# Storing the residual rows behind the third gather on GpSimd instead of behind the second expert's clip

## What was changed

The loop of four stores, with its wait on `x_biased` for each, moves from behind the definition of `step` to just behind `choose_up(2, 2)`, ahead of `clip_u(1)`. The waits for the stores' landing (`acc_set`) and for the zero rows (`zeros_out`) stay where they were, ahead of the loop over the steps.

```diff
             gather(2, 2, 0)
             choose_up(2, 2)
+            for t in range(NT):
+                pool.wait_ge(x_biased, 2 * t + 2)
+                pool.dma_start(acc_t[t], X[:, t, :]).then_inc(acc_set, 16)
             clip_u(1)
 
             def step(u, last=False):
@@
                 clip_u(u)
 
 
-            for t in range(NT):
-                pool.wait_ge(x_biased, 2 * t + 2)
-                pool.dma_start(acc_t[t], X[:, t, :]).then_inc(acc_set, 16)
             pool.wait_ge(zeros_out, 16)
             pool.wait_ge(acc_set, 16 * NT)
             with pool.Fori(2, E - 1) as u:
```

## The computation

```python
x = x + mixed @ w_out[l]                      # residual rows
h2 = rmsnorm(x, norm_ffn[l])
x = x + expert_ffn(h2, w_router[l], b_router[l], w_gate_up[l], b_gate_up[l], w_down[l], b_down[l])
return rmsnorm(x, norm_final)

# expert_ffn, for each block of rows xb of expert e (the tokens that chose e)
gu = xb @ w_gate_up[e] + b_gate_up[e]         # 1024 -> 2048
g, u = gu[:, 0::2], gu[:, 1::2]
g = jnp.minimum(g, SWIGLU_LIMIT)
u = jnp.clip(u, -SWIGLU_LIMIT, SWIGLU_LIMIT)
act = (u + 1.0) * (g * jax.nn.sigmoid(SWIGLU_ALPHA * g))
y = act @ w_down[e] + b_down[e]               # 1024 -> 1024
out = segment_sum(y * row_g[:, None], row_tok)   # weighted by the gate, added to its token
```

## Where the time went without the edit

| | us |
|---|---|
| time, median of 3 runs (lowest to highest) | 1556.07 (1551.97 to 1558.24) |
| time of the profiled execution / its span | 1555.94 / 1554.2 |
| TensorE / VectorE / ScalarE / GpSimd busy | 1468.9 / 1211.8 / 1024.1 / 361.2 |
| steady step of the loop (transposes of two neighbouring experts at 545.09 and 580.48 in the chain) | 35.39 |
| last bias add to `X` on VectorE (two adds, L1270): start, duration | 402.22, 1.28 |
| second expert's clip on GpSimd (L665): start, duration | 432.46, 2.12 |
| first expert's output scaled into `xy` on ScalarE (L890): start, duration | 441.23, 1.11 |
| gather's issue to landing over 30 gathers (L643): min, median, max | 8.5, 9.6, 11.3 |

### One profiled run, no edit

How to read it: one execution, slowest core, us unless ns; L and a number is a source line. 1 busy time by engine, 2 the same in 40 slices (tenths; PEclk the granted TensorE clock), 3 DMA queues, 4 the chain that set the end, 5 groups by cost and what they waited for, 6 DMA issues and landing times.

```text
span 1554.2 us, 19501 instructions
## 1 busy us (share of the span) xinstructions
PE 1468.9 (95%) x6820; PEld 1051.6 (68%) x6820; DVE 1211.8 (78%) x875; ACT 1024.1 (66%) x791; POOL 361.2 (23%) x296
## 2 busy tenths in 40 slices
PE   6998899995998999999999999999999999999983
PEld 5777777864666676667666667666676666766662
DVE  5579845538887888888888888888888888888881
ACT  4244663224676777777777777777777777777771
POOL 2060000016422222222233222222222222222212
PEclk9999999996999999999999999999999999999996
DMA  7121113554899999999999999999999999999943
GB/s 248 59 104 65 54 55 109 236 187 168 304 394 327 379 382 377 382 373 378 370 382 381 375 377 381 378 383 373 377 368 382 380 375 376 382 383 381 374 137 122
DMA packets 101454, 467.11 MB, mean 301 GB/s; under 512 B 14240, under 2 KB 14752, under 8 KB 68656
## 3 DMA queue, kind: packets, MB, share of 16 engines
q1 hardware_dynamic: 91088, 439.01, 73.4%
q0 software_dynamic: 10336, 27.70, 7.3%
HBM read 447.08 MB, written 19.60 MB: 300 GB/s over the span
## 4 chain that ended last, share of the span: by engine, by line
PE 84%; DVE 7%; DMA 3%; ACT 3%; issue 2%; POOL 1%; SPq 0%; POOLq 0%; ACTq 0%; PEldq 0%; DVEq 0%
PE ps L1344 26%; PE ps L1346 26%; PE ps L1345 26%; PE ps L1566 1%; PE ps L1583 1%; PE ps L1574 1%; DVE score L1027 1%; DVE score L1045 1%; DMA late_dram<-xy,y_tab 1%; DVE top L1043 1%; DMA late_dram<-X 1%; DVE wlo L969 1%; PE ps L1428 1%; ACT whi L745 1%; DMA xy<-h_dram,gather_tab 1%
## 5 line engine op out<-in xcount | busy, mean ns | idle before, releaser
L1216 DVE TENSOR_TENSOR lo<-raw,hi 128x2048 fp32r<-128x2048 f32 x384 | 874.3, 2290 | 177.9 <-ACT hi L860 177.8
L860 ACT ACTIVATE hi<-raw 128x2048 fp32r<-128x2048 f32 x384 | 735.8, 1916 | 203.9 <-PE ps L1346 202.8
L1344 PE MATMUL ps<-hi,xeh 128*96 128x512 f32 x1024 | 408.5, 399 | 0.0
L1346 PE MATMUL ps<-hi,xel 128*96 128x512 f32 x1024 | 403.3, 394 | 0.0
L1345 PE MATMUL ps<-lo,xeh 128*96 128x512 f32 x1024 | 403.0, 394 | 0.0
L1344 PEld LDWEIGHTS ps<-hi,xeh 128*96 128x96 f32 x1024 | 165.9, 162 | 79.5 <-DVE lo L1216 11.4
L1346 PEld LDWEIGHTS ps<-hi,xel 128*96 128x96 f32 x1024 | 166.1, 162 | 72.0
L1345 PEld LDWEIGHTS ps<-lo,xeh 128*96 128x96 f32 x1024 | 166.2, 162 | 66.9
L1344 PE MATMUL ps<-hi,aTh 128*96 128x512 f32 x512 | 205.0, 400 | 5.5 <-DVE aTl L1235 5.5
L1346 PE MATMUL ps<-hi,aTl 128*96 128x512 f32 x512 | 202.8, 396 | 0.0
L1345 PE MATMUL ps<-lo,aTh 128*96 128x512 f32 x512 | 202.7, 396 | 0.0
(11 more groups left out here) (220 smaller groups left out, 1340.1 us busy)
## 6 DMA issues: line engine op xcount, KB each, us to landing
raw<-in_w_gate_up_dram SPq DMA_DIRECT2D x256, 1024.0 KB, 7.6
raw<-in_w_down_dram SPq DMA_DIRECT2D x128, 1024.0 KB, 7.2
wraw<-in_w_in_dram SPq DMA_DIRECT2D x7, 2048.0 KB, 7.9
wraw<-in_w_out_dram SPq DMA_DIRECT2D x2, 2048.0 KB, 7.9
gates<-in_x_dram SPq DMA_DIRECT2D x4, 512.0 KB, 5.1
wraw<-in_w_attn_up_dram SPq DMA_DIRECT2D x2, 1024.0 KB, 5.1
wraw<-in_w_pool_up_dram SPq DMA_DIRECT2D x2, 1024.0 KB, 7.4
X<-in_x_dram SPq DMA_DIRECT2D x4, 512.0 KB, 5.0
```

Source lines behind the costliest of these rows:

```text
L860: s.activation(hi[:, half_of(off), :], raw[:, slot_of(off), :], ACT.Copy).then_inc(ehi_done, 1)
L1216: v_.tensor_tensor(lo[:, half_of(off), :], raw[:, slot_of(off), :], hi[:, half_of(off), :].bitcast(F32), ALU.subtract).then_inc(elo_done, 1)
L1344: m_(o, ah, bh, start=start, stop=False)
L1346: return m_(o, al, bh, start=False, stop=stop)
```

## Timing with the edit

Change in run time: -0.34%.

| | before | after |
|---|---|---|
| time, median of 20 runs, us (lowest to highest) | 1554.76 (1551.31 to 1562.87) | 1550.23 (1547.49 to 1552.69) |
| time of the profiled execution / its span, us | 1555.94 / 1554.2 | 1549.56 / 1547.8 |
| GpSimd waits for the store's landing ahead of the first scatter, us | 13.54 | 0 |
| TensorE idle ahead of expert 3's transposes, us | 4.38 | 0 |
| expert 2's to expert 4's transposes, us | 77.58 | 70.79 |

The ratio of the times is 0.9966, with a 95% interval of 0.9953 to 0.9978: faster by a third of a per cent, under the half per cent that the prediction set as its line.

A forecast was written before the change was run, and what follows sets the result against it. The prediction took TensorE to bound the expert loop at 35.39 us a step, with 6.80 us lost near its beginning. It summed 1556.07 - 6.8 = 1549.3 us, with a range of 1545.5 to 1553.0.

The forecast's parts named there:

- the half per cent that the prediction set as its line: Whole time: gain of 0.44%, just under 0.5%; chances: faster by over 0.5% 0.36, within 0.60, slower 0.04.
- What bounds the kernel, and the loss at one place: Expert loop: TensorE bounds it at 35.39 us a step; 6.80 us are lost from expert 2's to expert 4's transposes.
- The new times of the chain: GpSimd: first scatter near 443, third expert's gather near 455, its rows landing near 464, before TensorE asks at 467.34.
- The store's landing: Store issued behind the selection copy at 410.46, about 24 us earlier, should land near 426.
- The rival, that the early store holds up weights or the third gather: In the same DMA queues, stalling TensorE before 432: about 1562 us; slower by over 0.5% had chance 0.04.
- The size of the gain: Around expert 3's transposes: the whole 6.80 us go, 0.44% of the time.
- The starting point of the sum: Time of the kernel before, taken as 1556.07 us, from which 6.8 us were subtracted.

## Looking back

### Why the prediction was right, and where it was off

The main cause is the wait of GpSimd for the store's landing. It put the first scatter, and with it the gather of the fourth expert (number 3, counted from 0), behind the moment when TensorE needed the rows: the scaled output had been ready at 442.34, and GpSimd came free at 450.39. With the store moved, the scatter starts at 443.69 us instead of 451.30 and the gather at 454.91 instead of 463.40, TensorE's idle time ahead of those transposes falls from 4.38 us to none, and the median time falls from 1554.76 to 1550.23 us. Two further kernels keep the early store and were run beside the unchanged kernel, whose median was 1557.24 us there. With a second 2 MB store at the old place that nothing waits for, the kernel took 1551.22 us, a ratio of 0.9959, and TensorE did not wait at those transposes: the bytes bring no stall. With four loads of 768 bytes waited for there, it took 1563.09 us, 1.0044, and TensorE idled 10.88 us: the wait alone brings the loss back.

Step by step:

- **What bounds the kernel, and the loss at one place.** The prediction held that TensorE sets the pace at 35.39 us a step and that 6.80 us are lost at one set of transposes. In the trace after, the stretch from the third to the fifth expert's transposes fell from 77.58 to 70.79 us. That is 6.79 us less. The trace after came to the stretch 0.48 us later, which leaves 6.31, and the two spans differ by 6.4, so the rest of the path changed by only about 0.1 us. This held.
- **The new times of the chain.** Scatter near 443 and gather near 455 were forecast; they started at 443.69 and 454.91, and the rows were there when TensorE came for them at 467.83.
- **The store's landing.** It was forecast for about 426, which fits the 13.14 us that its last part took at its old place. At its new place the four parts took 10.3 to 20.0 us, and the last, issued at 412.8, can have landed as late as 432.8. This step was off by up to 7 us. It cost nothing, because the scatter had to wait until 443.69 for ScalarE in any case. Why the store takes longer there was not tried.
- **The rival, that the early store holds up weights or the third gather.** It did not come true: the third expert's transposes started at 432.43 against 431.95 with no wait, and 0.47 of these 0.48 us stand in the two chains already at the second expert's transposes, ahead of the store. TensorE was busy for all 32 us from 411 to 443 in the trace after.
- **The size of the gain.** The prediction took the 6.80 us of one trace as what every execution would give back. The medians of 20 runs differ by 4.53 us, and the ratio of 0.9966 is worth about 5.3 us of 1554.76 (its interval 3.4 to 7.3). A second trace of the unchanged kernel lost only 3.65 us in the same stretch, since the wait for the store, and then the stretch from the scatter's start to the gather's, took 1.05 and 1.66 us less. So 6.80 us was one value of a stall that changes from execution to execution, and by the medians the term was 2.27 us too large. That size is itself uncertain: in the 24 later runs the unchanged kernel's median was 1557.24 us, 2.48 above that of the 20, and 6.02 above that of the kernel with the second store that nothing waits for. The starting point of the sum was off as well: 1556.07 us was the median of three runs, 1.31 above that of 20. The two errors had opposite effects on the forecast, and that 1549.3 us was only 0.9 us too low is in part luck. The move stayed under half a per cent, which the prediction had held more likely. How the loss is spread over all executions stays open, since the others have no trace.

Part of the loss is the clock. Four windows of the kernel before, around the wait (columns: stretch, its length, busy time and count of TensorE, of its weight loads, of VectorE, ScalarE and GpSimd, then the granted clock as a share of 2.4 GHz, the busy share of the DMA engines and GB/s):

```profile
464.00:467.00 3.00, 3.00 (x15) 2.09 (x14) 2.52 (x2) 2.23 (x2) 2.36 (x2) 1.00 1.01 427
467.40:471.80 4.40, 0.11 (x1) 0.00 (x0) 3.08 (x2) 2.90 (x3) 2.11 (x1) 0.78 1.02 319
471.90:476.60 4.70, 4.70 (x16) 3.55 (x17) 2.82 (x3) 0.81 (x1) 0.57 (x1) 0.50 1.03 409
477.00:482.00 5.00, 5.00 (x24) 3.47 (x23) 2.27 (x1) 3.37 (x2) 0.00 (x0) 1.00 0.71 276
```

Behind the idle stretch the granted clock is 0.50, the lower level of 1.2 GHz, for 4.7 us, and then 1.00 again. Of the 6.80 us lost, 4.55 are the transposes' late start (471.89 against 431.95 + 35.39); the 2.25 us left are this slow stretch, as 4.7 us at half the clock cost about 2.35 by estimate. The other traces bear this out: with four waited loads the clock was 0.50 for 3.8 us behind the wait, and 1.97 us were lost beyond the late start; with two such loads instead of four the clock stayed at 1.00, and that part was 0.06. The Trainium skill, in "TensorE: Matmul & The Clock Gate", section "Part 1: The HAM clock gate", says that "the default state is throttled, and activity releases the throttle"; the trace agrees, with 1.00 ahead of the wait, 0.50 behind it and 1.00 later.

### What to carry to other kernels

Put a store where its data is ready and its wait where the data is needed: here the last add into the residual ended at 403.5 us, and the store was issued 31 us later for no reason but program order. An engine that is 23% busy, as GpSimd is here, can still set the time when one of its waits heads a chain through a single buffer; count how far ahead of its user the last transfer of that chain starts, and compare it with its landing time. Only what exceeds that slack can be won, and a stall that hangs on landing times should be read from more than one execution before it is taken as the gain.

### What was not expected of the hardware

The length of TensorE's idle time does not by itself say whether the clock falls. In the second trace of the unchanged kernel TensorE's wait of 1.84 us was followed by a mean clock of 0.61 over 2.7 us: it was 0.99 for the first 0.6 us and then 0.50, the lower level, for the next 3.0. In the kernel with the early store and two loads of 768 bytes waited for at the old place, a wait of 2.08 us was followed by 1.00. The stretch from expert 3's transposes on, in the windows of each (columns as above). The unchanged kernel's second trace:

```profile
470.80:473.50 2.70, 2.70 (x13) 2.10 (x14) 1.72 (x1) 1.76 (x2) 1.13 (x2) 0.61 1.01 410
```

The kernel with the two waited loads:

```profile
473.40:476.00 2.60, 2.60 (x17) 2.04 (x18) 1.92 (x1) 1.47 (x2) 0.83 (x2) 1.00 1.02 406
```

The first lost 1.65 us beyond the transposes' late start, the second 0.06. The DMA share is 1.01 and 1.02, so it does not tell the two apart; why the clock fell in one and not in the other stays open.

A waited load of 768 bytes on GpSimd's queue kept GpSimd idle 4.6 to 5.9 us beside the weight loads (DMA share 1.02 to 1.03). So two of them took 11.76 us from the first issue on (438.40 to 450.16), where the 2 MB of stores in the kernel before had taken 15.75 (434.64 to 450.39). Where the DMA engines were almost idle (share 0.06 from 403.5 to 406.2 in the kernel before), a load of 1.5 KB from the same table was waited for only 2.10 us. The Trainium skill, in "DMA: Bandwidth & Descriptors", section "Anatomy of one DMA — SWDGE (gpsimd) path", puts the fixed part of such a transfer at about 2.0 us. The load with the DMA engines almost idle agrees with that; those beside the weight loads do not, and there the measurement decides.
